# Transposed modulation chunks with one fused VectorE operation per 128 features, and a share of the weight splits on GpSimd

## The diff under test

- The modulation weights of the fourteen MLP chunks and the three head-slot chunks are read from transposed copies (`ada_w_t`, `kv_ada_w_t`, made outside the kernel). A piece is then 128 features by 1024 inputs, rows of 4 KB. One `tensor_tensor_reduce` multiplies it with `c_row`, the whole activated vector on every partition, sums it and adds the bias, and writes one column of `mod`. The sums on TensorE, their waits and the drains are gone.
- `c_row` is built in the opening: a broadcast load of 512 KB on ScalarE's queue, an exponential on ScalarE, three operations of 128x1024 on VectorE. `mask` and `pos_f` later share its memory, so the load of `mask` moves behind the second MLP.
- GpSimd subtracts the low half of the second query-and-key piece of each of the eight heads; VectorE no longer does.

```diff
     def ada(layer, cs):
+        return [((f"ada{layer}", c), (f"ada{layer}_t", 4 * c, 0), 4, D, tok(4, 0, D)) for c in cs]
...
+        wide = sb("wide", [P, D])
+        c_row = wide
...
+        pool_pieces = [slot_piece(s) + 1 for s in range(8)]
+        def low_split(p):
+            if p in pool_pieces:
+                return pool_low_ready, pool_pieces.index(p) + 1
+            return lo_ready, p + 1 - sum(q < p for q in pool_pieces)
...
-            def mod_columns(key):
-                i = matvec_index(key)
-                b = bank_take(pe, ("mod", key))
-                pe.wait_ge(matvec_done, i + 1)
-                for j in range(4):
-                    last = nc.tensor.matmul(bank[:, b, j:j + 1], acc[:, i % 3, j * P:(j + 1) * P], ones[:, 0:1],
-                                            start=True, stop=True)
...
-                pe.wait_ge(lo_ready, len(read_end) + 1 + ahead)
+                pe.wait_ge(*low_split(len(read_end) + ahead))
...
+            def mod_block(key, j, w):
+                i = ada_index(key)
+                name, c = key
+                at = col[{"ada0": "ada_b0", "ada1": "ada_b1", "adakv": "kv_b"}[name]] + 4 * c + j
+                return v.tensor_tensor_reduce(w, w, c_row[:, :], 1.0, params[:, at:at + 1], ALU.mult, ALU.add,
+                                              mod[:, 4 * i + j:4 * i + j + 1])
+            def matvec(key, j):
+                load = load_of[key, j, 0]
+                load_wait(dve, load)
+                ins = mod_block(key, j, loaded(load)[:, 0, :])
...
             def chunk_step(n):
                 dve.wait_ge(sem(f"chunk_in{n % 2}"), 16 * (n // 2 + 1))
-                for half in range(2):
-                    k, w = 2 * (n % 4) + half, chunk_buffers[n % 2][:, half, :]
-                    settle()
-                    if k == 0:
-                        ins = v.tensor_scalar(a, w, c_col[:, 0:1], None, ALU.mult)
-                    else:
-                        ins = v.scalar_tensor_tensor(a, w, c_col[:, k:k + 1], a, ALU.mult, ALU.add)
...
+                mod_block(matvec_order[n // 4], n % 4, chunk_buffers[n % 2]).then_inc(sem("chunk_read"), 1)
...
+            dve.wait_ge(sem("row_exp"), 1)
+            link(v.tensor_scalar(c_wide, c_wide, 1.0, None, ALU.add))
+            settle()
+            link(v.reciprocal(c_wide, c_wide))
+            settle()
+            link(v.tensor_tensor(c_row[:, :], c_wide, c_row[:, :], ALU.mult))
...
+            a.dma_start(c_row[:, :], row(dram["c"][0], D)).then_inc(sem("row_in"), 16)
...
-            a.dma_start(mask[:, :], dram["mask"]).then_inc(sem("const_in"), 16)
+            act.wait_ge(sem("row_in"), 16)
+            a.activation(c_wide, c_row[:, :], ACT.Exp, scale=-1.0).then_inc(sem("row_exp"), 1)
...
+            def split_low(p):                      # on GpSimd
+                pool.wait_ge(*read_end[p - PIECES])
+                pool.wait_ge(hi_ready, p + 1)
+                g_.tensor_tensor(piece_view(wlo, p), raw_view(p), piece_view(whi, p).bitcast(F32),
+                                 ALU.subtract).then_inc(pool_low_ready, 1)
...
                 if k == rstd_at[("diff", 0)]:
+                    for s in range(3):
+                        split_low(pool_pieces[s])
                     pool.wait_ge(sem("diff_scored"), 1)
-                    for n in range(4):
-                        chunk_load(n)
+                    chunk_load(0)
+                    chunk_load(1)
+                    split_low(pool_pieces[3])
+                    chunk_load(2)
+                    chunk_load(3)
+                    split_low(pool_pieces[4])
                 roots(k)
                 if rstd_at[("diff", 0)] <= k < rstd_at[("diff", 4)]:
...
+                    u = k - rstd_at[("diff", 0)]
+                    chunk_load(4 + 2 * u)
+                    chunk_load(5 + 2 * u)
+                    if u < 3:
+                        split_low(pool_pieces[5 + u])
```

More of the change, by code:

```diff
@@ L56 @@
 ATT = 4
-MOD_SLOTS = (4,)
 CHUNKS = (4, 5, 8)
@@ L125, in ada, with ada_by_rows @@
     def ada(layer, cs):
+        return [((f"ada{layer}", c), (f"ada{layer}_t", 4 * c, 0), 4, D, tok(4, 0, D)) for c in cs]
+    def ada_by_rows(layer, cs):
         return [((f"ada{layer}", c), (f"ada{layer}", 0, c * W), KT, W, tok(KT, 0, W)) for c in cs]
@@ L153, in a_v_part @@
         return (("a_v", c), name, kt, w, parts[j:j + 1])
-    plan += ada(0, (2, 0)) + [a_v_part(0, 0), a_v_part(0, 1)] + ada(0, (3, 1))
+    plan += ada_by_rows(0, (2, 0)) + [a_v_part(0, 0), a_v_part(0, 1)] + ada_by_rows(0, (3, 1))
     plan += [a_v_part(c, j) for c, j in ((1, 0), (1, 1), (0, 2), (0, 3), (1, 2), (1, 3))]
@@ L161, in weight_plan @@
     for i, c in enumerate(ROWS):
-        plan += ada(0, (c,)) + first_six[2 * i:2 * i + 2]
+        plan += ada_by_rows(0, (c,)) + first_six[2 * i:2 * i + 2]
     plan += [(("a_out_end", i),) + c[1:4] + (c[4][3:],) for i, c in enumerate(a_out)]
@@ L167, in weight_plan @@
     q_rest = b_in[1]
-    plan += ada(1, range(6, 8)) + w_kv[:2] + cmp + w_kv[2:] + b_in[:1] + b_in[2:]
+    plan += ada_by_rows(1, range(6, 8)) + w_kv[:2] + cmp + w_kv[2:] + b_in[:1] + b_in[2:]
     plan += [q_rest[:4] + (q_rest[4][:2],), (("b_in_end", 1),) + q_rest[1:4] + (q_rest[4][2:],)]
@@ L172, in weight_plan @@
         plan += [((tag, c[0][1]),) + c[1:4] + (c[4][lo:hi],) for c in b_out]
-        plan += ada(1, range(8, 10)) if lo == 0 else []
+        plan += ada_by_rows(1, range(8, 10)) if lo == 0 else []
     m1 = mlp("m1")
@@ L252, in build @@
         tmp = att[:, 0:2 * W].rearrange("p (b c) -> p b c", c=W)
-        acc = sb("acc", [P, 3, W])
+        acc = sb("acc", [P, 2, W])
         early_sums = [ex[:, :, :].rearrange("p a c -> p (a c)")[:, i * W:(i + 1) * W] for i in range(3)] + [att[:, 0:W]]
@@ L259, in build @@
         c_col = sb("c_col", [P, KT])
+        wide = sb("wide", [P, D])
+        c_row = wide
         c_tmp = sb("c_tmp", [P, KT])
         c_raw = params[:, col["c"]:col["c"] + KT]
+        c_wide = extra[:, 0:D]
         ident = sb("ident", [P, P])
@@ L264, in build @@
         mhalf = sb("mhalf", [P, 32])
-        mask = sb("mask", [P, STRIP])
+        mask = wide[:, 2 * (T + TT):2 * (T + TT) + STRIP]
         stat = sb("stat", [P, 32])
@@ L331, in build @@
         pos_h = extra[:, 512:512 + 2 * (T + TT)].rearrange("p (i c) -> p i c", i=2).bitcast(I32)
-        pos_f = sb("pos_f", [P, 2, T + TT])
-        c_pad = pos_f[:, :, :].rearrange("p i c -> p (i c)")[:, 0:KT * 32].rearrange("p (k m) -> p k m", m=32)
+        pos_f = wide[:, 0:2 * (T + TT)].rearrange("p (i c) -> p i c", i=2)
+        c_pad = sb("c_pad", [P, KT, 32])
         pos_q = sb("pos_q", [P, TT])
@@ L365, in build @@
         drained = [sem(f"drained{i}") for i in range(BANKS)]
-        matvec_done = sem("matvec_done")
         mod_drained = sem("mod_drained")
@@ L369, in build @@
         lo_ready = sem("lo_ready")
+        pool_low_ready = sem("pool_low_ready")
         pieces_read = sem("pieces_read")
@@ L434, in build @@
         matvec_order = [ada_order[c] for c in CHUNKS] + ada_order[10:22] + ada_order[26:28]
-        drain_order = [ada_order[c] for c in opening + CHUNKS[:2] + ROWS + CHUNKS[2:]] + ada_order[10:]
+        drain_order = [ada_order[c] for c in opening + CHUNKS[:2] + ROWS[:1] + CHUNKS[2:] + ROWS[1:]] + ada_order[10:]
         def drained_by(*chunks):
             return max(drain_order.index(ada_order[c]) for c in chunks) + 1
-        chunk_buffers = [xn[:, i, :].rearrange("p (k n) -> p k n", n=W) for i in range(2)]
+        chunk_buffers = [xn[:, i, :] for i in range(2)]
         late = [ada_order[c] for c in ROWS] + ada_order[22:26]
@@ L446, in ada_index @@
             return ada_order.index(key)
-        def matvec_index(key):
-            return matvec_order.index(key)
         block = ctx.enter_context(nc.Block())
@@ L457, in _ @@
         def _(pe):
-            def mod_columns(key):
-                i = matvec_index(key)
-                b = bank_take(pe, ("mod", key))
-                pe.wait_ge(matvec_done, i + 1)
-                for j in range(4):
-                    last = nc.tensor.matmul(bank[:, b, j:j + 1], acc[:, i % 3, j * P:(j + 1) * P], ones[:, 0:1],
-                                            start=True, stop=True)
-                last.then_inc(filled[b], 1)
             def turn(name, t, src=xn, tiles=KT):
@@ L764, in lookup, with mlp @@
                 last.then_inc(filled[b], 1)
-            def mlp(tag, ada=(), before_last=None, beside=None, inside=None, first_ride=1):
-                ada = list(ada)
+            def mlp(tag, before_last=None, beside=None, inside=None):
                 wait = token_split if tag in LAZY else pair_split
@@ L804, in down @@
                     read_end.append((sem("mlp_y"), 4 * int(tag[1]) + 4))
-                def ride():
-                    if ada:
-                        mod_columns(ada.pop(0))
                 up(0)
@@ L814, in mlp @@
                         beside(c - 2)
```

(92 more changed lines are left out.)

## The program it belongs to

```python
c_act = jax.nn.silu(c)                                     # (1, 1024)
for layer in range(2):
    mod = (c_act @ ada_w[layer] + ada_b[layer])[:, None, :]
    sh_a, sc_a, gt_a, sh_m, sc_m, gt_m = jnp.split(mod, 6, axis=-1)
    h = modulate(rms_norm(x, attn_norm[layer]), sh_a, sc_a)    # h * (1 + sc) + sh
    mix = diff_attention(h, ...) if layer < 1 else nsa_attention(h, ..., *shared)
    x = x + gt_a * mix
    h = modulate(rms_norm(x, mlp_norm[layer]), sh_m, sc_m)
    x = x + gt_m * jnp.square(jax.nn.relu(h @ w1[layer])) @ w2[layer]
    if layer == 0:
        kv_mod = (c_act @ kv_ada_w + kv_ada_b)[:, None, :]
        shared = nsa_shared_kv(modulate(rms_norm(x, kv_norm), *jnp.split(kv_mod, 2, -1)), ...)
x = rms_norm(x, final_norm)
# then two layers more (latent attention, block attention), unmodulated, each with an MLP of the same size
```

## Where the time went without the edit

| | |
|---|---|
| runs | 1329.41, 1335.19, 1333.03 us |
| span of the profiled execution | 1332.1 us |
| TensorE busy | 1285.9 us (97%) |
| VectorE busy | 859.2 us (64%) |
| ScalarE busy | 691.9 us (52%) |
| GpSimd busy | 134.1 us (10%) |
| read from HBM | 264.83 MB, 200 GB/s over the span |

### One profiled run, no edit

How to read it: one execution, slowest core, us unless ns; L and a number is a source line. 1 busy time by engine, 2 the same in 40 slices (tenths; PEclk the granted TensorE clock), 3 DMA queues, 4 the chain that set the end, 5 groups by cost and what they waited for, 6 DMA issues and landing times.

```text
span 1332.1 us, 22075 instructions
## 1 busy us (share of the span) xinstructions
PE 1285.9 (97%) x8536; PEld 1109.5 (83%) x8536; DVE 859.2 (64%) x1510; ACT 691.9 (52%) x1217; POOL 134.1 (10%) x154
## 2 busy tenths in 40 slices
PE   6999999999999999999999989999999999999999
PEld 2788898988888855899988866899988787899997
DVE  3478599999577576786555775755565666654453
ACT  2556464345355566554444774644443656654542
POOL 0012111001000000110100230010100110010100
PEclk8999999999999999999999999999999999999999
DMA  9988559999688341377553442495555454456550
GB/s 348 327 258 316 193 172 330 335 344 329 229 253 251 104 174 64 128 272 248 180 181 102 132 156 66 128 326 180 179 173 171 140 192 143 143 190 191 188 158 32
DMA packets 146311, 267.41 MB, mean 201 GB/s; under 512 B 11040, under 2 KB 50208, under 8 KB 145824
## 3 DMA queue, kind: packets, MB, share of 16 engines
q1 hardware_dynamic: 141856, 257.23, 58.6%
q0 software_dynamic: 1728, 6.29, 1.5%
q10 hardware_dynamic: 2624, 2.49, 0.6%
HBM read 264.83 MB, written 1.15 MB: 200 GB/s over the span
## 4 chain that ended last, share of the span: by engine, by line
PE 73%; DVE 11%; issue 6%; ACT 4%; DMA 4%; POOL 1%; SPq 1%; DVEq 0%; ACTq 0%; POOLq 0%
PE bank L548 14%; PE bank L550 13%; PE bank L549 13%; PE ps_s L548 4%; PE ps_s L549 4%; PE ps_s L550 4%; PE ps_p L550 4%; PE ps_p L548 3%; PE ps_p L549 3%; DVE wlo L1638 3%; DVE acc L1657 3%; DMA wring<-in_mlp_w 2%; ACT whi L2790 1%; PE ps_s L1343 1%; DMA wring<-in_ada_w 1%
## 5 line engine op out<-in xcount | busy, mean ns | idle before, releaser
L1638 DVE TENSOR_TENSOR wlo<-wring,whi 128x1024 fp32r<-128x1024 f32 (+1 forms) x376 | 454.8, 1219 | 268.9 <-ACT whi L2790 267.6
L2790 ACT ACTIVATE whi<-wring 128x1024 fp32r<-128x1024 f32 (+1 forms) x376 | 388.3, 1045 | 371.2 <-PE bank L550 131.1
L548 PE MATMUL bank<-h_hi,whi 128*128 128x256 f32 (+1 forms) x1224 | 349.2, 285 | 2.3 <-DVE h_lo L1843 1.4
L549 PE MATMUL bank<-h_lo,whi 128*128 128x256 f32 (+1 forms) x1224 | 346.2, 283 | 0.0
L550 PE MATMUL bank<-h_hi,wlo 128*128 128x256 f32 (+1 forms) x1224 | 346.1, 283 | 0.0
L548 PEld LDWEIGHTS bank<-h_hi,whi 128*128 128x128 f32 (+1 forms) x1224 | 234.0, 191 | 7.1 <-issue 5.9
L549 PEld LDWEIGHTS bank<-h_lo,whi 128*128 128x128 f32 (+1 forms) x1224 | 234.1, 191 | 0.7
L550 PEld LDWEIGHTS bank<-h_hi,wlo 128*128 128x128 f32 (+1 forms) x1224 | 234.1, 191 | 0.0
L3461 POOL TENSOR_TENSOR ex<-ex 128x512 f32<-128x512 f32 x64 | 79.4, 1245 | 680.7 <-ACT g_hi L2921 680.7
L548 PE MATMUL ps_s<-whi,g_hi 128*128 128x512 f32 x256 | 101.7, 397 | 0.6 <-DVE wlo L1638 0.6
L548 PE MATMUL ps_p<-whi,g_hi 128*128 128x512 f32 x256 | 100.1, 391 | 0.0
(11 more groups left out here) (399 smaller groups left out, 1815.3 us busy)
## 6 DMA issues: line engine op xcount, KB each, us to landing
wring<-in_mlp_w SPq DMA_DIRECT2D x128, 512.0 KB, 4.9
wring<-in_ada_w SPq DMA_DIRECT2D x84, 512.0 KB, 7.5
wring<-in_mlp_w_in SPq DMA_DIRECT2D x64, 512.0 KB, 3.9
wring<-in_mlp_w_out SPq DMA_DIRECT2D x64, 512.0 KB, 4.2
wring<-in_a_w_in SPq DMA_DIRECT2D x24, 512.0 KB, 8.2
wring<-in_moba_w_qkv SPq DMA_DIRECT2D x24, 512.0 KB, 4.0
wring<-in_kv_ada_w SPq DMA_DIRECT2D x16, 512.0 KB, 8.1
xn<-in_ada_w POOLq DMA_DIRECT2D x12, 512.0 KB, 5.4
```

Source lines behind the costliest of these rows:

```text
L548: nc.tensor.matmul(out, lh, rh, start=first, stop=False, skip_group_check=mixed)
L549: nc.tensor.matmul(out, lh, rl, start=False, stop=False, skip_group_check=mixed)
L1638: v.tensor_tensor(piece_view(wlo, p), raw_view(p), piece_view(whi, p).bitcast(F32), ALU.subtract).then_inc(lo_ready, 1)
L2790: a.activation(piece_view(whi, p), raw_view(p), ACT.Copy).then_inc(hi_ready, 1)
```

## Forecast, written ahead of the run

The prediction took VectorE to bound the first MLP, with transfers next. Gains of 9 us there, 1.5 in the second MLP and 2 in the head slots, less 1.5 in the opening, gave 1333 minus 11: 1322 us, range 1312 to 1331.

## Timing with the edit

The kernel now needs 0.56% less time.

The changed kernel takes 1323.81 us (median of five runs, 1323.24 to 1324.73) against 1333.03 us; the ratio is 0.9944, 95% interval 0.9925 to 0.9963, so it is 0.37 to 0.75% faster. The profiled executions differ by 10.6 us (1332.1 to 1321.5 us of span).

What follows compares the result with a forecast made beforehand.

Steps and rivals of the forecast that it cites:

- 1.5 were forecast: Second MLP: it loses its two column sums, a gain of some 1.5 us.
- the 9 us for the first MLP: First MLP: 23.6 instead of 25.2 us a round for five and a half rounds, a gain of 9 us.
- the 2 us of gain counted for the head slots: Head slots: VectorE sheds a 1.24 us split and about 0.7 us of modulation per slot; 2 us gained in all.
- the 1.5 us of loss counted for the opening: Opening: a 512 KB broadcast and three wide VectorE operations come ahead of work TensorE waits for; 1.5 us lost.
- a sum of 24.6 us for eight weight pieces: First MLP, kernel before: VectorE's eight splits, two low halves and sixteen modulation operations make 24.6 us, so VectorE holds it.
- TensorE would need 22.5 us: First MLP: TensorE's pace for eight weight pieces, 22.5 us, taken from the last MLP, which has no modulation.
- VectorE's new sum: First MLP after the change: VectorE's eight pieces need 21.9 us, with the fused operation estimated at 1.3 us.
- the next limit: First MLP after the change: transfers hold next, sixteen pieces of 0.524 MB at about 355 GB/s, 23.6 us a round.
- The rows it named: First MLP, kernel before, 240 to 300 us: profile rows cited for transfers at 0.93 of the engines with 338 GB/s.
- The prediction's route to the other side: Head slots: GpSimd's subtraction comes late, 2 us lost in each of eight slots, 1343 us; slower was given 0.09.

## Review

### Why the prediction was right in its sum and wrong in some of its steps

The kernel became 9.2 us faster (1333.03 to 1323.81 us) where 11 us were forecast, and the main cause is where it was forecast: the first MLP takes 9.5 us less from the norm's root ahead of it to the root behind it (198.9 to 189.4 us). The second MLP gave 1.8 us where 1.5 were forecast. That the sum came so close is partly luck: the 9 us for the first MLP rest on a limit that is not there, and the 2 us of gain counted for the head slots and the 1.5 us of loss counted for the opening, which came out at 0.5 and 0.0 us, nearly cancel.

**What held the first MLP.** The prediction said that VectorE holds it, by a sum of 24.6 us for eight weight pieces, and that TensorE would need 22.5 us. That left out TensorE's own share in the modulation: the column sums, 0.95 us a chunk, two chunks a round. With VectorE relieved, TensorE was busy throughout at 24.2 us a round, right behind VectorE. The two limits were nearly level. In the kernel before, with three of four column sums left out, the stage took 198.6 us; with VectorE's modulation operations at half width, 197.2 us; with both, 188.9 us. Neither alone is worth 2 us, both together 10.0. This is the main cause of the gain. The change removes both at a stroke, because a sum along the free dimension of a transposed piece needs no TensorE. The transposed layout, with its rows of 4 KB, was not needed for it: the run with both reliefs kept rows of 2 KB and came to about the same stage time.

**What holds it now.** The prediction put VectorE's new sum at 21.9 us for eight pieces (its own terms add up to 21.7), below TensorE's 22.5, and took transfers at about 355 GB/s as the next limit, 23.6 us a round. The rows it named show 338 GB/s and no limit. The round came out at 23.9 us, so the size was right, but the ceiling is not there. The kernel before itself moves 390 GB/s from 12 to 34 us, in its opening. With the fused operation at half width and all bytes loaded, the transfers ran at 385 GB/s from 205 to 240 us and the stage took 186.4 us. The Trainium skill, "DMA: Bandwidth & Descriptors", section Specifications, gives about 358 GB/s as a core's share of HBM and 435 GB/s for the fabric, and its section on bandwidth adds that a core whose neighbour is idle is not held to the share; the trace with its 385 GB/s agrees. With half the bytes and the full operation the stage took the same 186.4 us. VectorE and the transfers share the 3.0 us that are left above this: in this stage a split now takes 1.31 us, a fused operation 1.39 us with its read-out and a low half 0.95 us, 23.5 us for a round (8 x 1.31 + 8 x 1.39 + 2 x 0.95), which is above TensorE's 22.4. That alone cost nothing: with half the bytes the same sum was 23.4 us and the stage 186.4. It seems to cost when pieces come late as well, because an engine without slack cannot make up the wait; this is argued, not shown. Nor are the 3.0 us fixed: in the run with GpSimd's subtractions given back to VectorE, the same code took 187.6 us in this stage. Two steps failed here: a transfer ceiling was put where none is, though the engine that frees the ring's slots was itself late, and VectorE's sum came out 1.6 us a round too low (fused operation 1.3 us estimated and 1.39 measured, low half 0.70 and 0.95, split 1.24 and 1.31).

**The head slots.** The prediction counted 2 us of gain, since VectorE sheds work and TensorE is busy nearly throughout. It was 0.5 us in the profiled pair, and not by the change: the kernel before lost 1.6 us there to a lower granted clock, and another trace of the same code at the full clock has 92.7 us, against 93.8 in the changed kernel. By that one trace the change as built lost about 1 us at the same clock. The cause is the subtraction on GpSimd: with it given back to VectorE, everything else as changed, the head slots took 89.3 instead of 93.8 us and the kernel 1318.68 us, 0.991 of the kernel before where the whole change has 0.994. The prediction's route to the other side was this queue on GpSimd, priced at 2 us in each of eight slots (with 5 us won in the MLP, its own terms give 1344 us and not 1343); it cost 4.4 us in all, so it did not turn the result. One subtraction takes 2.4 to 2.8 us on GpSimd and 1.22 us on VectorE. It stands ahead of the root that VectorE needs, and VectorE, whose work it was to relieve, waited 7.4 us for that root, and not at all with the subtraction given back. The Trainium skill, "GPSIMD Engine Reference", section Engine selection, puts two-input elementwise work on GpSimd at about twice VectorE's time; the trace agrees with 2.0 to 2.3 times.

**The opening.** A loss of 1.5 us was forecast for the broadcast and three wide operations. It was 0.0 us in the profiled pair, though one of the three, the reciprocal, took 6.55 us: the chain of work that ended last runs there over the first weights from HBM (transfers of 13.06 and 11.47 us), and none of the three operations stands in it. The 0.0 is partly luck, since the clock was lower before (0.85 against 1.00). Over four traces each, the head slots' first transfer comes at 70.8 to 72.1 us without these operations and at 71.8 to 72.3 us with them, 0.6 us later on the mean.

**Given back.** Behind the second MLP the changed kernel's profile is 1.5 us longer, which is not due to the change but goes with the granted clock: one stretch of the third layer's attention, between two roots on GpSimd some 60 us ahead of its MLP's first squares, took 10.7 us before and 12.2 us after, but 9.0, 9.0 and 10.6 us in three runs that keep the changed code of that layer, and 9.0, 9.0 and 12.2 us in three runs of the kernel before with edits elsewhere.

### What to carry to other kernels

Before sizing what comes after a bound engine is relieved, add up every engine's work for one round, also the small operations that belong to the work being changed: here two limits within 4% of each other gave 0.3 and 1.7 us alone and 10.0 us when both went. A rate that transfers reach while another engine decides when buffers come free is a lower bound of the rate, not its ceiling. And before work moves to an idle engine, look at what stands behind it in that engine's queue: here a short operation that others waited for cost 4.4 us more than the moved work saved.

### What the runs showed of the hardware

- A reciprocal over 128x1024 took 6.55 us on VectorE, against 1.23 us for a product of the same size.
- VectorE's two-input operations became slower with the change, though nothing in them was changed: in the first MLP's stretch the mean low-half subtraction of 128x512 rose from 0.68 to 0.95 us with the change and the split of 128x1024 from 1.26 to 1.31 us, while the mean square on GpSimd rose from 1.52 to 1.77 us in the same stretch; with the fused operation at half width the first two were 0.69 and 1.23 us. That the two engines hold each other up there is likely, but no run isolated it.
- TensorE's granted clock fell for a short time in a few places, not in every run. In one stretch of the third layer's attention, in the kernel before, after TensorE had waited 1.56 us for ScalarE, nine matmuls of 512 columns started 0.43 us apart, the lower level of 1.2 GHz, and the next ones 0.24 us apart, the higher of 2.4. In the changed kernel twelve did. Over the whole stretch a granted clock of 1.00 goes with 9.0 us (four traces), 0.84 with 10.6 to 10.7 (two) and 0.72 with 12.2 (two), with the code of before and with the changed code in each.
- Another fall stands in the head slots of the kernel before. After 24 products of one column each, as the trace counts them (2.74 us), seven matmuls of 512 columns started 0.43 us apart, the lower level. Three of the four traces with these 24 products show such a fall, and none of the four with the 16 that the change leaves there. Whether having fewer of them is the reason was not tried.
